# The gather before the experts, split into a 64-column part and a 448-column part

### Which function is being tuned?

```python
h = rmsnorm(x, norm2_g[l]) * (1 + sc2) + sh2
...
for e in range(N_EXPERTS):
    hid = jax.nn.silu(ht @ w_gate[e]) * (ht @ w_up[e])
    out = out + gates[:, e:e + 1] * (hid @ w_down[e])
```

### What does the change do?

The selection matrix's first 64 columns are gathered ahead of the first `gate_up`, into the PSUM banks 4 and 6, eight tiles of 64 columns in each; the other 448 columns are gathered behind it (`gather_rest`), through banks 4 to 7. The rows on VectorE are placed anew: four, the evictions of the first part, four more, and then one ahead of each eviction of the second part. GpSimd copies the first window after the first part and the others after the second. The row of `b_ada` (`brow`) is loaded earlier, in two pieces, to other addresses. ("..." marks lines left out.)

```diff
-            def windows(r, g):
-                for i in range(4):
+            def windows(r, g, i0=0, i1=4):
+                for i in range(i0, i1):
                     first = pool.value_load(base_i[0:1, bass.ds(E * r + 4 * g + i, 1)], min_val=0, max_val=PAIRS)
                     free = GU_END[i - 2] if i > 1 else GU_END[i + 2] - 24
                     pool.wait_ge(pe_chunk, PE0 + EXP_CHUNKS * E * r + 24 * g + free)
                     nc.gpsimd.tensor_copy(hE[i % 2], span).then_inc(win_ok, 1)
             pool.wait_ge(pad_ok, 3)
+            pool.wait_ge(gat_ok, H)
+            for i in range(2):
+                n0 = G2 * D + i * HALF
+                pool.dma_start(brow[i], b_ada[0:1, n0:n0 + HALF]).then_inc(brow_in, 16)
             pool.wait_ge(base_ok, ROUNDS)
             pool.wait_ge(hg_act, KT // 2)
             pool.wait_ge(hg_dve, KT // 2)
-            pool.dma_start(brow, b_ada[0:1, G2 * D:(G2 + 1) * D]).then_inc(brow_in, 16)
-            with pool.Fori(0, E // 4) as g:
+            windows(0, 0, 0, 1)
+            pool.wait_ge(hg_act, KT)
+            pool.wait_ge(hg_dve, KT)
+            windows(0, 0, 1, 4)
+            with pool.Fori(1, E // 4) as g:
                 windows(0, g)
...
             act.wait_ge(ab2_in, 32)
+            act.wait_ge(gf_ps, 1)
+            for t in range(KT // 2):
+                A.activation(hTc[:, t, 0:SLOTS], PS[:, 4, t * SLOTS:(t + 1) * SLOTS], ACT.Identity, scale=A2[:, t:t + 1],
+                             bias=B2[:, t:t + 1]).then_inc(hg_act, 1)
             for t in range(0, KT, 2):
                 act.wait_ge(ga_ps, t + 1)
-                A.activation(hTc[:, t, :], PS[:, t % 4, :], ACT.Identity, scale=A2[:, t:t + 1],
+                A.activation(hTc[:, t, SLOTS:PAIRS], PS[:, 4 + t % 4, SLOTS:PAIRS], ACT.Identity, scale=A2[:, t:t + 1],
                              bias=B2[:, t:t + 1]).then_inc(hg_act, 1)
...
+            for _ in range(4):
+                row()
+            dve.wait_ge(ab2_in, 32)
+            dve.wait_ge(gf_ps, 2)
+            for t in range(KT // 2, KT):
+                V.tensor_scalar(hTc[:, t, 0:SLOTS], PS[:, 6, (t - KT // 2) * SLOTS:(t - KT // 2 + 1) * SLOTS],
+                                A2[:, t:t + 1], B2[:, t:t + 1], ALU.mult, ALU.add).then_inc(hg_dve, 1)
+            for _ in range(4):
+                row()
             build_sel(0, 0)
             for t in range(1, KT, 2):
                 row()
-                row()
                 dve.wait_ge(ga_ps, t + 1)
-                if t == 1:
-                    dve.wait_ge(ab2_in, 32)
-                V.tensor_scalar(hTc[:, t, :], PS[:, t % 4, :], A2[:, t:t + 1], B2[:, t:t + 1], ALU.mult,
-                                ALU.add).then_inc(hg_dve, 1)
+                V.tensor_scalar(hTc[:, t, SLOTS:PAIRS], PS[:, 4 + t % 4, SLOTS:PAIRS], A2[:, t:t + 1], B2[:, t:t + 1],
+                                ALU.mult, ALU.add).then_inc(hg_dve, 1)
...
             pe.wait_ge(gat_ok, H)
             for t in range(KT):
-                if t >= 4:
-                    pe.wait_ge((hg_act, hg_dve)[t % 2], t // 2 - 1)
                 for h in range(H):
-                    last = mm(PS[:, t % 4, :], x1[:, h, t::KT], selc[:, h], start=(h == 0), stop=(h == H - 1))
-                last.then_inc(ga_ps, 1)
-            pe.wait_ge(hg_act, KT // 2)
-            pe.wait_ge(hg_dve, KT // 2)
+                    last = mm(PS[:, 4 + t // (KT // 2) * 2, t % (KT // 2) * SLOTS:(t % (KT // 2) + 1) * SLOTS],
+                              x1[:, h, t::KT], selc[:, h, 0:SLOTS], start=(h == 0), stop=(h == H - 1))
+                if t % (KT // 2) == KT // 2 - 1:
+                    last.then_inc(gf_ps, 1)
+            def gather_rest():
+                pe.wait_ge(base_ok, ROUNDS)
+                pe.wait_ge(hg_act, KT // 2)
+                pe.wait_ge(hg_dve, KT // 2)
+                for t in range(KT):
+                    if t >= 4:
+                        pe.wait_ge((hg_act, hg_dve)[t % 2], KT // 2 + t // 2 - 1)
+                    for h in range(H):
+                        last = mm(PS[:, 4 + t % 4, SLOTS:PAIRS], x1[:, h, t::KT], selc[:, h, SLOTS:PAIRS],
+                                  start=(h == 0), stop=(h == H - 1))
+                    last.then_inc(ga_ps, 1)
+                pe.wait_ge(hg_act, KT)
+                pe.wait_ge(hg_dve, KT)
...
             gate_up(0, 0)
+            gather_rest()
             pe.wait_ge(rows_ok, len(ROWS))
-            pe.wait_ge(brow_in, 16)
+            pe.wait_ge(brow_in, 32)
             for b in range(4):
                 mm(PS[:, 4 + b, :], ones, g2b[:, 512 * b:512 * b + 512], start=True, stop=False)
-                last = mm(PS[:, 4 + b, :], ones[0:1, :], brow[:, 512 * b:512 * b + 512], start=False, stop=True)
+                last = mm(PS[:, 4 + b, :], ones[0:1, :], brow[b // 2][:, 512 * (b % 2):512 * (b % 2) + 512], start=False, stop=True)
             last.then_inc(fin_ps, 1)
```

More of the change, by code:

```diff
@@ L281, in layer_kernel @@
         iota_pairs = gysq[:, 0:PAIRS]
-        brow = W[0:1, 0:D]
+        brow = [W[0:1, 1024:2048], W[0:1, 4096:5120]]
         selc = W[:, 0:2 * PAIRS].rearrange("p (h n) -> p h n", h=H)
@@ L360, in layer_kernel @@
         eq_ok, sel_ok = sem("eq_ok"), sem("sel_ok")
-        ga_ps, hg_act, hg_dve = sem("ga_ps"), sem("hg_act"), sem("hg_dve")
+        gf_ps, ga_ps, hg_act, hg_dve = sem("gf_ps"), sem("ga_ps"), sem("hg_act"), sem("hg_dve")
         ex_ok, silu_st, hid_ok, hd_ps, hidT_ok = sem("ex_ok"), sem("silu_st"), sem("hid_ok"), sem("hd_ps"), sem("hidT_ok")
```

### What did one profiled run look like?

How to read it: one execution, slowest core, us unless ns; L and a number is a source line. 1 busy time by engine, 2 the same in 40 slices (tenths; PEclk the granted TensorE clock), 3 DMA queues, 4 the chain that set the end, 5 groups by cost and what they waited for, 6 DMA issues and landing times.

```text
span 1513.7 us, 14865 instructions
## 1 busy us (share of the span) xinstructions
PE 1343.4 (89%) x5779; PEld 684.8 (45%) x5779; DVE 677.4 (45%) x1043; ACT 143.4 (9%) x394; POOL 56.8 (4%) x67
## 2 busy tenths in 40 slices
PE   3899999988799889989889889889899889988985
PEld 2778778777688542323223323223233333322321
DVE  6637677495978642242152142232233333223224
ACT  2120000194000210000000000000000000000002
POOL 1000000012000000000000000000000000000000
PEclk9899999999899799999999999999999999999998
DMA  9999999914899668999999999999999999999992
GB/s 346 400 398 402 402 365 350 350 57 132 328 355 411 244 269 339 425 429 424 425 428 427 424 428 426 425 426 427 425 427 426 428 423 426 428 426 426 426 422 91
DMA packets 101051, 569.02 MB, mean 376 GB/s; under 512 B 5104, under 2 KB 23792, under 8 KB 67600
## 3 DMA queue, kind: packets, MB, share of 16 engines
q1 hardware_dynamic: 100480, 567.67, 92.1%
q0 software_dynamic: 528, 0.78, 0.3%
HBM read 566.27 MB, written 2.16 MB: 376 GB/s over the span
## 4 chain that ended last, share of the span: by engine, by line
PE 72%; DMA 16%; DVE 6%; issue 3%; ACT 1%; SPq 0%; DVEq 0%; ACTq 0%
PE PS L1442 23%; DMA ring<-in_w_up 15%; PE PS L1465 12%; PE PS L1240 11%; PE PS L1424 8%; PE PS L1349 6%; PE PS L1245 4%; DVE W L828 2%; PE PS L1406 2%; DVE W L1125 1%; PE PS L1215 1%; DMA ring<-in_w_ada 1%; PE PS L1332 1%; PE PS L1254 0%; PE PS L1324 0%
## 5 line engine op out<-in xcount | busy, mean ns | idle before, releaser
L1442 PE MATMUL PS<-ring,W 128*64 128x512 f32 x1024 | 242.7, 633 | 33.8 <-DMA ring<-in_w_up 33.8
L1465 PE MATMUL PS<-ring,W 128*64 128x512 f32 x1024 | 233.5, 610 | 27.2 <-DVE W L1125 15.5
L1442 PE MATMUL PS<-ring,gysq 128*64 128x512 f32 x1024 | 227.6, 600 | 13.1 <-DMA ring<-in_w_up 9.2
L828 DVE SCALAR_TENSOR_TENSOR W<-ring,sm,W 128x1024 f32<-128x1024 f32 x180 | 230.8, 1282 | 17.6 <-DMA ring<-in_w_ada 4.0
L1103 DVE TENSOR_TENSOR r<-r,PS 128x512 f32<-128x512 f32 x128 | 87.9, 687 | 198.3 <-PE PS L1424 198.3
L1240 PE MATMUL PS<-r,ring 128*128 128x256 f32 x768 | 168.3, 382 | 1.7 <-ACT r L622 1.7
L1442 PEld LDWEIGHTS PS<-ring,W 128*64 128x64 f32 x1024 | 82.0, 146 | 188.7 <-issue 188.7
L1108 DVE TENSOR_SCALAR W<-W 128x256 f32<-128x256 f32 x32 | 21.4, 670 | 320.8 <-ACT W L761 320.8
L1240 PEld LDWEIGHTS PS<-r,ring 128*128 128x128 f32 x768 | 146.9, 192 | 23.3 <-ACT r L622 1.8
L1442 PEld LDWEIGHTS PS<-ring,gysq 128*64 128x64 f32 x1024 | 77.7, 138 | 160.8 <-issue 160.8
L1465 PEld LDWEIGHTS PS<-ring,W 128*64 128x64 f32 x1024 | 76.2, 140 | 163.4 <-issue 144.8
(11 more groups left out here) (232 smaller groups left out, 781.9 us busy)
## 6 DMA issues: line engine op xcount, KB each, us to landing
ring<-in_w_gate SPq DMA_DIRECT2D x64, 2048.0 KB, 24.9
ring<-in_w_up SPq DMA_DIRECT2D x64, 2048.0 KB, 26.9
ring<-in_w_down SPq DMA_DIRECT2D x64, 2048.0 KB, 25.9
ring<-in_w_ada SPq DMA_DIRECT2D x32, 2048.0 KB, 12.3
ring<-in_w_qkv SPq DMA_DIRECT2D x17, 2048.0 KB, 14.7
ring<-in_w_ada SPq DMA_DIRECT2D x32, 1024.0 KB, 16.5
ring<-in_w_o SPq DMA_DIRECT2D x8, 2048.0 KB, 14.0
ring<-u_scr SPq DMA_DIRECT2D x2, 2048.0 KB, 13.6
```

The source lines that it names most:

```text
L828: ins = V.scalar_tensor_tensor(total, w, cT[:, t:t + 1], total, ALU.mult, ALU.add)
L1442: last = mm(PS[64 * j:64 * j + 64, i % 2, :].rearrange("p (m n) -> p m n", m=2), hE[i % 2][:, k], w[:, :, t, 256 * j:256 * j + 256], start ...
L1465: last = mm(PS[64 * q:64 * q + 64, 4 + i2, :], hidT[:, b, 64 * j:64 * j + 64], w[:, b, 512 * ch:512 * ch + 512], start=(j + b == 0), stop= ...
```

### How fast was the old version?

| what | before |
|---|---|
| median of three runs | 1515.66 us |
| profiled execution, its own time | 1515.81 us |
| its span | 1513.7 us |
| TensorE matmul busy | 1343.4 us (89%) |
| VectorE busy | 677.4 us (45%) |
| hardware DMA queue, share of 16 engines | 92.1% |
| bytes moved, mean rate | 569.02 MB, 376 GB/s |
| chain that ended last | PE 72%, DMA 16%, DVE 6%, issue 3% |
| one row of `w_ada` on VectorE (L828) | 1282 ns |

### What happened to the run time?

Run time went up by 0.97%.

The kernel became slower: 1532.4 us, median of five runs (1531.04 to 1532.66), against 1515.87 us for the kernel before, run beside it. The ratio is 1.0097 with a 95% interval of 1.0082 to 1.0113. The traced execution took 1532.66 us, with a span of 1530.8 us against 1513.7.

The account below looks back on a forecast made before the run. TensorE was taken to bound the kernel up to the first experts, then the weight loads. Late rows and five loads move the load of 588.76 us to near 603, so 13 us more: 1528.5 us, range 1521 to 1536.

Parts of the forecast that it names:

- a second pass over the same weights: In the gather: the narrow pass of 64 columns still loads all 64 weights; 14 us, with the wide pass about 26.3.
- the pace of records with hardly any columns: Lower bound for the narrow pass: 16 such records took 1.68 us, 0.105 us each, giving 6.7 us.
- the full duration of a weight load: Upper bound for the narrow pass: the gather's weight loads take 0.294 us, partly overlapped, giving 18.8 us.
- the early first product: First expert's product: starts near 538 us instead of 552, ends near 554, and its early end frees nothing.
- both paths: Up to the load of 588.76 us: late rows and loads move it near 603; TensorE alone would come 12 us later.
- The delay up to load 12: The load issued at 588.76 us before follows near 603 us, behind five back-to-back loads of 4.9 us each.
- the longer path: Through the loads: last row near 579 us, then five loads back to back, load 12 near 603 us.
- TensorE's sum: TensorE's delay up to load 12: 14 + 26.3 + 2 more of evictions, less 29.74, so 12 us.
- the forecast took 26.3: The wide pass keeps 448 of 512 columns: about 26.3 us, 1.64 us for each of its 16 tiles.
- The case that the prediction kept against itself: Strongest way to no slowdown: narrow pass of 6.7 us, delay 6.4 us, time 1522; chance of "same" 0.11.
- The rest of the weight stream follows load 12 one for one: From the load of 588.76 us the DMA engines are full at 427 GB/s; whatever delays it delays the end.

### Why was the prediction right, and where it was short?

The prediction was 1528.5 us with a range of 1521 to 1536; 1532.4 us was measured, against 1515.87 us for the kernel before. Its direction and its mechanism hold, and its size was 3.9 us short. In what follows the narrow pass is the gather of the first 64 columns, the wide pass that of the other 448, and load 12 (the experts' weight loads are counted from 0) the load from which on the DMA engines are full, before and after the change.

**The main cause, a second pass over the same weights: right.** The gather's 64 weight loads are made twice. The narrow pass was taken as 14 us and took 14.13, while the wide pass took only 5.38 us less than the whole gather had (24.36 against 29.74), so the split costs TensorE 8.75 us. With the narrow pass left out, the kernel took 1520.83 us instead of 1532.4. It was then still 5.7 us above the kernel before, run beside it (1515.17); in its traced execution (1518.17 us) the late weight loads held load 12 back by 2.6 us, and three of its six runs took some 6 us more than that one, for a reason that no trace shows. The narrow pass was sized between the pace of records with hardly any columns (6.7 us) and the full duration of a weight load (18.8 us); the choice of 14 between them was an estimate without a reason, and that it came out to within 0.2 us was luck. An experiment that started the pass at full clock still gave 13.79 us, with TensorE's loading of weights busy throughout, so weight loads are what sets its length.

**Nothing is gained from the early first product: right, but the reason given was half of it.** The prediction said that the early product (the first expert's gate and up) frees nothing since the last eight rows of `w_ada` on VectorE now wait for the wide pass and the weight loads are issued in order. That was so: load 7 (it goes into the slot of the last four rows) went out 28.3 us later than before, at 576.69 us. But with the rows taken early and load 7 out at 546.7 us the kernel still took 1532.84 us, because the ring of eight slots fills up: load 12 goes into a slot that the second expert's gate and up product frees, and that product stands behind the wide pass and the sum of the rows into `g2b`. The prediction gave both paths, 14 us by the loads and 12 by TensorE, and the runs show that they are indeed two: with the rows early alone the time did not fall, with most of the sum of the rows left out alone it took 1529.46 us, with both 1518.47 us.

**The delay up to load 12: right, in part by luck.** Load 12 was forecast near 603 us and issued at 602.22, against 588.76 before. The forecast came there through the loads, as the longer path; measured, the loads would have let it move from 601.3 us on (12.5 us of delay, not 14), and TensorE held it until 602.22 (13.5 us, not 12). Inside TensorE's sum, terms were off and cancelled in part. The wide pass was scaled by its columns from a gather whose first 4.4 us had run at a granted clock of 0.54; the bare proportion is 26.0 us, the forecast took 26.3, and 24.36 was measured at a clock of 1.00. The sum of the rows was taken as unchanged, where it took 12.16 us instead of 8.46, at a clock of 0.51 for most of it, and began 0.88 us after the wide pass. Why the clock fell there, in this kernel and in the one with the rows early, and not in three other traces, no run settles. The case that the prediction kept against itself, a narrow pass of 6.7 us, was priced at 6.4 us of delay, which its terms do not give: they make 5.3 us through TensorE and 6.7 through the loads.

**The rest of the weight stream follows load 12 one for one: right.** In every trace the span ends a fixed time after load 12 can move data, once the slow clock at the end is taken off. "Can move data" is the later of its issue and of load 7's issue plus 24.6 us, where loads 7 to 11 stand in line ahead of it; "excess" is what the last down product and scatter took over the 14.78 us of before. In "rows early" the last eight rows of `w_ada` were taken ahead of the wide pass, in "sum mostly left out" one of the eight matmuls of the sum of the rows was kept, and in "wide matmuls ahead" six matmuls of 512 columns stood in front of the narrow pass.

| kernel | load 12 can move data, us | span, us | span less that | excess, us | rest |
|---|---|---|---|---|---|
| before | 588.76 | 1513.7 | 924.9 | 0 | 924.9 |
| after | 602.22 | 1530.8 | 928.6 | 3.1 | 925.5 |
| rows early | 602.93 | 1531.4 | 928.5 | 3.3 | 925.2 |
| sum mostly left out | 601.8 | 1528.3 | 926.5 | 1.4 | 925.1 |
| both | 591.47 | 1516.5 | 925.0 | 0 | 925.0 |
| wide matmuls ahead | 603.0 | 1528.1 | 925.1 | 0 | 925.1 |
| narrow pass left out | 591.4 | 1516.3 | 924.9 | 0 | 924.9 |

**The missing term: TensorE's clock at the end.** The prediction put nothing behind load 12, and this is the step that was short. In the traced execution the last down product and scatter took 17.88 us instead of 14.78, at a granted clock near 0.85 where it had been 1.00; these 3.1 us are most of the 3.9 that the forecast lacked. Why the clock falls there, in some of the kernels and not in others, no run here settles.

The Trainium skill ("TensorE: Matmul & The Clock Gate", section "LDWEIGHTS (loading the stationary operand)") says that a weight load's time goes by the columns of the stationary operand. The traces agree that the moving columns do not shorten it: the loads took 294 ns (median) ahead of 448 moving columns and 310 ns ahead of 64, the latter at the lower clock.

### What carries over to other kernels?

Splitting a matmul along its moving columns repeats every weight load, and a part of 64 columns out of 512 cost not an eighth of the pass but nearly half of it (14.13 of 29.74 us); count the weight loads before the columns. Where a stream of loads at full bandwidth follows, ask which load begins it, and what all it waits for: here a later product and the loads ahead of it in line, two paths that had to be shortened together. Starting one consumer earlier brings nothing if the ring fills up before the next consumer can release a slot.

### What did the runs show of the hardware?

The granted clock stayed at 0.50 (1.2 GHz) through the gather of the first 64 columns, though TensorE's records leave no gap (9.47 of 9.50 us busy). Where that pass began at 1.00, behind six matmuls of 512 columns put in front of it, the clock fell to 0.51 within it, again with no gap in the records. A busy share near 1 in the profile is thus no sign that the clock is full. The Trainium skill ("TensorE: Matmul & The Clock Gate", section "Part 1: The HAM clock gate") says that activity releases the throttle; here 14.13 us of back-to-back records went by without that, and what the difference was no run shows.

A weight load of 128x128 f32 took 190 ns from a tile read in order and 294 ns (median) from the gather's tokens, read with a step of 16 elements, both at full clock for the most part. The pace of the records differs as well, at full clock: 16 records with one column and weights read in order took 1.68 us, 0.105 us each, and 16 of the 64-column pass took 3.00 us, 0.19 us each. The Trainium skill ("SBUF — State Buffer", section "Door 1: The DMA port swizzle") says that each access to a new 16-byte line pays a penalty; the numbers would fit that, but no run here changed the step alone.
